# Forty weight splits of the latent attention's projections move from VectorE to GpSimd

**Profiler page.** One profiled execution on the slowest core, in us unless ns is written; L12 is line 12 of the kernel. 1 busy time (PEld: TensorE's weight loads), 2 busy tenths in 40 slices (PEclk: granted clock), 3 DMA queues, 4 the chain that ended last, 5 costly groups with the idle time before them and its releaser, 6 DMA issues.

```text
span 4113.2 us, 67140 instructions
## 1 busy us (share of the span) xinstructions
PE 3928.4 (96%) x28266; PEld 3664.7 (89%) x28266; DVE 2532.6 (62%) x4344; ACT 1877.4 (46%) x2731; POOL 610.1 (15%) x474
## 2 busy tenths in 40 slices
PE   7999999999999988988999999999999999999998
PEld 7886889999999988887999999999999888888878
DVE  4454466666666677777555567777545455555565
ACT  3333345444444545555444444555444344444454
POOL 1000001000000120000000028888700000000011
PEclk9898999999999999999999999999999999999999
DMA  4432346666665554343656668888876677777744
GB/s 161 157 122 73 104 125 200 203 206 202 203 203 167 157 162 136 127 131 117 190 184 186 186 185 190 206 203 205 217 224 207 195 236 237 230 239 230 237 149 139
DMA packets 266414, 743.47 MB, mean 181 GB/s; under 512 B 60478, under 2 KB 87518, under 8 KB 265983
## 3 DMA queue, kind: packets, MB, share of 16 engines
q1 hardware_dynamic: 215422, 688.69, 54.0%
q0 software_dynamic: 50688, 50.49, 6.0%
HBM read 703.23 MB, written 35.83 MB: 180 GB/s over the span
## 4 chain that ended last, share of the span: by engine, by line
PE 76%; DVE 14%; ACT 6%; issue 2%; POOL 1%; DMA 0%; SPq 0%; DVEq 0%; ACTq 0%; POOLq 0%
PE ps L1192 51%; PE ps L1376 17%; DVE spl L1749 6%; ACT sph L1471 4%; PE ps L1201 2%; DVE t L1760 2%; PE ps L1301 1%; PE ps L1329 1%; DVE t L1671 1%; DVE t L1982 1%; PE ps L1311 1%; PE ps L1253 1%; POOL total L2102 1%; DVE t L1942 0%; ACT t L1550 0%
## 5 line engine op out<-in xcount | busy, mean ns | idle before, releaser
L1192 PE MATMUL ps<-hcat,sph 128*128 128x256 f32 x11840 | 2175.8, 286 | 64.7 <-DVE spl L1749 37.1
L1749 DVE TENSOR_TENSOR spl<-raw,sph 128x1024 fp32r<-128x1024 f32 (+2 forms) x1292 | 1543.8, 1197 | 1000.3 <-ACT sph L1471 999.0
L1192 PEld LDWEIGHTS ps<-hcat,sph 128*128 128x128 f32 x11840 | 1863.6, 194 | 90.4 <-DVE spl L1749 45.3
L1192 PE MATMUL ps<-hcat,spl 128*128 128x256 f32 x5920 | 1684.3, 285 | 0.0
L1471 ACT ACTIVATE sph<-raw 128x1024 fp32r<-128x1024 f32 (+2 forms) x1292 | 1315.2, 1025 | 797.5 <-PE ps L1192 530.2
L1192 PEld LDWEIGHTS ps<-hcat,spl 128*128 128x128 f32 x5920 | 1146.1, 194 | 0.0
L1192 PE MATMUL ps<-t,sph 128*128 128x256 f32 x3488 | 633.7, 284 | 32.2 <-DVE spl L1749 15.1
L1376 PE MATMUL ps<-sph,t 128*128 128x512 f32 x2048 | 646.2, 397 | 9.1 <-DVE t L2067 9.1
L1192 PEld LDWEIGHTS ps<-t,sph 128*128 128x128 f32 x3488 | 542.1, 191 | 40.0 <-DVE spl L1749 19.9
L1192 PE MATMUL ps<-t,spl 128*128 128x256 f32 x1744 | 493.2, 283 | 0.0
L1376 PEld LDWEIGHTS ps<-sph,t 128*128 128x128 f32 x2048 | 386.1, 189 | 102.8 <-DVE t L2067 9.3
(11 more groups left out here) (245 smaller groups left out, 2361.0 us busy)
## 6 DMA issues: line engine op xcount, KB each, us to landing
raw<-in_u_dense SPq DMA_DIRECT2D x256, 512.0 KB, 4.5
raw<-in_peer_v SPq DMA_DIRECT2D x256, 512.0 KB, 4.6
raw<-in_w_up SPq DMA_DIRECT2D x176, 512.0 KB, 4.3
raw<-in_w_down SPq DMA_DIRECT2D x80, 512.0 KB, 4.3
raw<-in_w_in SPq DMA_DIRECT2D x52, 512.0 KB, 4.1
gates_scratch<-t POOLq DMA_DIRECT2D x32, 512.0 KB, 2.9
raw<-in_w_xr SPq DMA_DIRECT2D x32, 512.0 KB, 4.1
raw<-in_w_yr SPq DMA_DIRECT2D x32, 512.0 KB, 3.9
```

Of the source, the lines that this page charges most:

```text
L1192: ins = e.matmul(o, lhsT=a[c][:, j * 128:(j + 1) * 128], rhs=L["x"][d][:, n, :], start=k0 + j + c + d == 0, stop=k0 + j == last and c == 1)
L1749: e.tensor_tensor(l[:, 0:p["n"]], raw_ap[p["raw"]][:, 0:p["n"]], h[:, 0:p["n"]].bitcast(fp32), ALU.subtract).then_inc(*V.up(("lo", s[1])))
```

**Old kernel.**

- profiled execution's own time: 4115.08 us
- its span: 4113.2 us
- busy over the span: PE, DVE, ACT, POOL: 3928.4, 2532.6, 1877.4, 610.1 us
- mean granted TensorE clock, of full speed: 0.974
- busy from 1570 to 1945 us (375 us): PE, DVE, ACT, POOL: 327.5, 275.8, 213.8, 0.0 us
- granted clock in that stretch: 0.95

**Task.**

```python
def mla_branch(c_q, c_kv, k_r, q_norm, w_uq, kv_norm, w_ukv, w_attn_o):
    q = (rms_norm(c_q, q_norm) @ w_uq).reshape(B, S, N_HEADS_2, QK_HEAD_DIM)   # 16 heads of 128 + 64
    q_nope = q[..., :QK_NOPE_DIM]
    q_pe = rope(q[..., QK_NOPE_DIM:], pos)
    kv = (rms_norm(c_kv, kv_norm) @ w_ukv).reshape(B, S, N_HEADS_2, QK_NOPE_DIM + V_HEAD_DIM)
    k_nope, v = kv[..., :QK_NOPE_DIM], kv[..., QK_NOPE_DIM:]
    k_pe = rope(k_r[:, :, None, :], pos)[:, :, 0, :]
    ...  # causal softmax attention over the heads, then @ w_attn_o
```

**Patch.** The 24 pieces of `w_qn` and `w_qp` and the 16 pieces of `w_kn` get `cut=2`: GpSimd subtracts in place of VectorE. The pieces of `w_v`, and all others, stay as they were.

```diff
-    def linT(srcs, x, xk, kind, n=0, ks=None, made=None, norm=None, **more):
+    def linT(srcs, x, xk, kind, n=0, ks=None, made=None, norm=None, cut=1, **more):
...
-            p, nk = piece(src), src.free_size() // 128
+            p, nk = piece(src, cut), src.free_size() // 128
...
-    def roped(srcs, x, xk, dst, after, made, norm):
+    def roped(srcs, x, xk, dst, after, made, norm, cut=1):
...
-            yield from linT(srcs, x, xk, "rope", norm=norm, made=ended, dst=dst, sw=b.ap, sw_free=b_free, after=after)
+            yield from linT(srcs, x, xk, "rope", norm=norm, cut=cut, made=ended, dst=dst, sw=b.ap, sw_free=b_free, after=after)
...
         for j in range(2):
-            yield from linT([D["w_qn"][2 * p + j]], Lq, lq, "copy", norm=NQ, made=made, dst=qn[:, j, :], after=after, eng=turn())
-        yield from roped([D["w_qp"][p]], Lq, lq, qp, after, made, NQ)
+            yield from linT([D["w_qn"][2 * p + j]], Lq, lq, "copy", cut=2, norm=NQ, made=made, dst=qn[:, j, :], after=after, eng=turn())
+        yield from roped([D["w_qp"][p]], Lq, lq, qp, after, made, NQ, 2)
         for j in range(2):
-            yield from linT([D["w_kn"][2 * p + j]], Lk, lk, "copy", norm=NK, made=made, dst=kn[:, j, :], after=after, eng=turn())
+            yield from linT([D["w_kn"][2 * p + j]], Lk, lk, "copy", cut=2, norm=NK, made=made, dst=kn[:, j, :], after=after, eng=turn())
```

**Effect.** New time over old: 1.0018, so close to no change.

The changed kernel is slightly slower: its time is 1.0018 times that of the kernel before, 95% interval 1.0012 to 1.0024, or about 7.4 us. The medians, of 20 runs each, are 4124.72 and 4118.55 us, 6.2 us apart; the ratio goes by all the runs.

The account below looks back on a forecast made before the run. It took VectorE's in-order queue to hold up TensorE in this stage; 45 us of standing against 47.7 us given back was called level, and a judged 7 us loss made 4123.4 into 4130 us, 8 times in 10 between 4111 and 4152.

Parts of the forecast that it names:

- VectorE is relieved of 33.8 us of subtractions and of 13.9 us of waiting in front of them, 47.7 us in all.: Among recurrences and softmaxes, VectorE loses 40 subtractions, 33.8 us, and 13.9 us of queue waiting for ScalarE's rounding of 768-column pieces.
- GpSimd would need 2.19 and 1.46 us for a piece, 75.9 us in all.: Estimate scaled from one 256-column operation of 0.73 us: 24 pieces at 2.19 us and 16 at 1.46 us.
- Few direct waits for GpSimd.: TensorE needs about 2.1 and 1.4 us per piece and has three finished pieces in hand, so it seldom waits for GpSimd.
- VectorE would lose about 45 us by standing, against 47.7 us given back.: The engines exclude each other by whole two-SBUF-input operations; 60% of GpSimd's 75.9 us meets such work, 45 us.
- The waits would fall at random, on the recurrence and on the 1024-column subtractions.: Waits of up to 2.2 us each fall randomly into the recurrence's chain of short operations and on 1024-column subtractions.
- A net loss of 7 us, 4130 us.: Whole kernel: books about level, but waits on the recurrence's chain make it 7 us slower, 4123.4 + 7 = 4130 us.
- slower by over 0.2%: Outcome for the whole kernel's time, given a chance of 0.45.
- within 0.2%: Outcome for the whole kernel's time, given a chance of 0.31.
- The strongest way to the other side: Exclusion hits mostly idle or PSUM-reading moments; VectorE's queue is 30 us shorter, a third from TensorE's waits: 4113 us.

**Why the prediction was right.**

The main cause of the 7.4 us: GpSimd and VectorE take turns, by whole instructions, when GpSimd reads SBUF and VectorE has two SBUF inputs. The relief of VectorE is paid back almost in full by its own operations standing behind GpSimd's, and the standing falls on the recurrence, whose results TensorE waits for. The number that shows it: with GpSimd's subtractions replaced by fills, which read nothing and took longer (77.8 against 69.3 us), the kernel ended at 0.9969 of the time before instead of 1.0018. The stage from the first to the last scan of the recurrence took 382.4 instead of 401.8 us; before the change it took 394.7 us.

Point by point:

- *VectorE is relieved of 33.8 us of subtractions and of 13.9 us of waiting in front of them, 47.7 us in all.* The 33.8 us were right as work removed. The 13.9 us were not given back: VectorE's idle time in the stage was 104.6 us before, 109.3 us after and 119.5 us with the fills, since it then waited for TensorE elsewhere (before line 1671, which scales projections out of PSUM, 14.9 in place of 3.6 us). With the exclusion taken away, VectorE's busy time in the stage was 262.9 us (fills) and 260.7 us (GpSimd writes one column of each piece and signals at once) against 290.1 before. (Neighbouring instructions overlap by some 0.1 us in the records, which busy time counts once and a sum of durations twice, so the difference is 29.4 us with GpSimd signalling at once, and not 33.8.) The relief is worth 12.3 to 15.6 us of the stage.
- *GpSimd would need 2.19 and 1.46 us for a piece, 75.9 us in all.* It took 1.96 and 1.42 us, 46.9 + 22.4 = 69.3 us, and that with the time in which it stood behind VectorE.
- *Few direct waits for GpSimd.* Right as far as the runs show: against pieces that were ready at once, the fills cost 3.3 us of stage, of which 2.2 us may be a `tensor_scalar` of VectorE that the fills stretched, and the two ratios were not told apart.
- *VectorE would lose about 45 us by standing, against 47.7 us given back.* The mechanism was right, the size too high: the taps, the scan and the line behind it grew by 32.5 us, 47% of GpSimd's 69.3 us and not 60% of 75.9. The books came out level nevertheless (VectorE busy for 292.5 against 290.1 us), since the saving was 33.8 us and not 47.7: both sides were too high, by 12.5 and 13.9 us, and cancelled. That is luck.
- *The waits would fall at random, on the recurrence and on the 1024-column subtractions.* Half wrong. They are not at random: the order of the steps puts the 768-column pieces beside the convolution's taps (482 to 1202 ns for the third of three) and the 512-column pieces beside the scan (691 to 1250 ns). The 1024-column subtractions did not grow (1220 to 1228 ns).
- *A net loss of 7 us, 4130 us.* Measured 7.4 us by the ratio, 7.1 us in the stage and 6.2 us between the medians, of which the one after is 4124.72 us; the forecast stood on 4123.4 us for the kernel before, whose 20 runs have a median of 4118.55. The 7 us were a judgement between two large terms, not a sum, and their closeness is partly luck; by the chances, "slower by over 0.2%" (0.45) was likelier than "within 0.2%" (0.31), which the 0.18% fell into. The runs give the terms in the stage: from before to fills, -12.3 us; from fills to the change, +19.4 us; together +7.1 us.

The strongest way to the other side was that the exclusion would hit idle or PSUM-reading moments. It did not: the 32.5 us of standing nearly equal the 33.8 us of relief. With GpSimd not reading, the kernel ended on that side: about 12.8 us under the kernel before.

Had the exclusion not been seen in the trace of before, it could be read in the Trainium skill: "SBUF — State Buffer", section "Who interferes with whom", says that a VectorE instruction with two SBUF inputs contends with a GpSimd instruction that reads SBUF, not with one that only writes it, and that the shared pair of ports is "an exclusive lock". The runs agree: the scan took 1250 ns on average with GpSimd subtracting, 692 ns with the fills.

Two readings were traps. The idle time of the weight loads was put down to GpSimd's pieces, 19.3 us in 7 waits, while the matmuls' waits at the same places name line 1686, 17.7 us: both were awaited, and in the timeline the copies end last, at 1728.4 us, 0.9 us after GpSimd's second piece (1727.4 us). And the shares of busy time gave no sign of the cause: VectorE's are 62 and 61% of the span, before and after. The means of unchanged groups gave it.

What stays open: how the 19.4 us divide between longer chains and VectorE's fuller queue. Where VectorE kept its 40 subtractions and GpSimd subtracted constants that nobody awaited, VectorE's busy time grew by 41.5 us and the stage by 40.0 us. In the change, against the fills, VectorE's busy time grew by 29.6 us and the stage by 19.4 us. A hold may cost more when VectorE's queue is fuller, but the granted clock differs too (0.91 against 0.95), and no run here separates these.

**What to carry to other kernels.**

Before work is moved from VectorE to GpSimd, ask which operands it reads and what VectorE will run beside it: if both read SBUF, and VectorE has two SBUF inputs, count the overlap, up to GpSimd's whole duration, against VectorE, and not zero. Here it was about half of that duration: 33.8 us moved away became 69.3 us on GpSimd and came back as 32.5 us of standing, on the chain that TensorE waited for. If it must be moved, cut it into short instructions: pieces of 256 columns in place of 768 and 512 took back most of the loss (ratio 1.0002 in place of 1.0018), although GpSimd worked 13.7 us longer. And compare the mean duration of unchanged operations before and after: that is where a lock shows.

**What the runs showed of the hardware that was not expected.**

- The standing is inside the busy time. The scan's 1.82 us count as busy, so VectorE's busy share hides what it lost.
- The two engines alternate when both have work waiting: where three 768-column pieces follow each other, each of the three short taps stands behind a piece, where alone it takes 0.48 us. The first and the last tap of one such run, with the last piece between them:

```profile
1762.52 1.36 DVE L1760 SCALAR_TENSOR_TENSOR t<-t,vec 128x255 f32<-128x255 f32 x1 [0.67 <-ACT t L1444]
...
1765.52 1.97 POOL L2094 TENSOR_TENSOR spl<-raw,sph 128x768 fp32r<-128x768 f32 x1
...
1765.87 1.90 DVE L1760 SCALAR_TENSOR_TENSOR t<-t,vec 128x253 f32<-128x253 f32 x1
```

- Fills on GpSimd, which read nothing, did stretch one VectorE operation, the `tensor_scalar` of line 1675, a single SBUF input of 256 float32 columns. Once it took 0.76 us (columns: start us, us):

```profile
1576.70 0.76 DVE L1675 TENSOR_SCALAR t<-t 128x256 f32<-128x256 f32 x1 [0.48 <-ACT t L1450]
```

That is in the run with the fills; alone it took 0.29 us. A GpSimd fill had begun at 1576.58. The same section of the Trainium skill's "SBUF — State Buffer" says that `tensor_scalar` can enter a mode that uses both ports and then contends with GpSimd; this row agrees, and over the stage it came to about 2.2 us (15 such operations, 441 against 295 ns on average).
